# Seven-product form for six pairs in the down projection, and another queue order in the convolution stage

## The chip, the cores and the metric

The kernel runs on one core of one Trainium2 chip. The metric is the device time of one execution in microseconds (us), as the median of several runs.

## The reference

Two trunk layers of a decoder work on 1024 prompt tokens and 8 x 8 sample tokens, 1088 in all, with a model width of 1024. Each layer has a mixer (layer 0: short convolution and latent attention with a paged cache; layer 1: a 31-tap convolution module and a spatial gating unit) and a feed-forward part of inner width 2816, everything in float32:

```python
def swiglu(h, wg, wu, wd):
    return (jax.nn.silu(h @ wg) * (h @ wu)) @ wd
...
        f = swiglu(h, p['w_ffn_gate'][l], p['w_ffn_up'][l], p['w_ffn_down'][l])
        x = x + g_f * rmsnorm(f, p['norm_ffn_post'][l])
```

## The kernel before, in words

**Three passes.** Activations lie transposed, 128 rows of a tile on partitions and tokens along the free axis in four quarters of Q = 272. Every float32 operand is split into a high part (a copy by ScalarE into fp32r) and a low part (the operand less the high part, by GpSimd or VectorE), and each product is three matmuls: high x high, high x low, low x high. One matmul is 128x128 weights on 272 tokens.

**The up projection** (`stage_tail`, class `Halves`). Block f (256 of the 2816 inner columns; f = 0 is done earlier in plain form, f = 1 to 10 here) has a gate batch (`mat` 0) and an up batch (`mat` 1), each with two units, n = 0 and 1, for the two halves of the tokens. A unit is one 2x2 block product in seven products instead of eight (`strassen`, L787, 12 matmuls each, 84 a unit). ScalarE copies product a out of its bank (`copy_a`, L1074; the fourth product j = 3 then goes to the same bank), VectorE adds the others to it (`add_b` to `add_21`), ScalarE makes the sigmoid, VectorE multiplies (`multiply`, L1663). In the up batch this gives the hidden values, which ScalarE and VectorE split (`hidden_high`, `hidden_low`, L1667); SyncE stores them to DRAM (`hid_spill`, `store_hid`, L653). The weights of the next batch are combined by VectorE (`part_sum`, L1616 to L1626) and split by ScalarE and GpSimd (`part_high` L1072, `part_low` L1421) during the last unit of a batch (`soon`). Each engine has its order written out by hand in its own `half(u)`.

**The down projection.** 22 row tiles of 128 inner rows are worked off in chunks of 2, 2, 4, 4, 4 and 6 (`CHUNKS`). A chunk makes 32 outputs (8 column tiles x 4 quarters; `down`, L828, three matmuls per row tile); VectorE takes each from its bank and adds it to `Y` (`take`, L1803 and L1806), in the last chunk `finish` (L1822), behind which the norm follows. Weights go through two raw buffers (`load_down`, L662), ScalarE and GpSimd split them (`down_high` L1280, `down_low` L1432), and the hidden rows come back from DRAM into `HS` (`load_hid`, L608).

**The convolution stage** (`stage_cd`, layer 1). Units n of 24 matmuls of the combined projection fill banks; ScalarE takes gates (L3845), VectorE the rest (`take_a`, L4172). Beside them the 31 taps are shared between VectorE (L4082) and the pair ScalarE (`product`, L3822) and GpSimd (`add`, L3997); the samples' taps are ScalarE's (`window_tap`, L3839) and are summed by VectorE (`reduce`, L4100). SyncE loads weight tiles (L3613), which ScalarE (L3807) and GpSimd (L3984) split.

Of the kernel before, what the change touches and what calls it, by code (L numbers as in the profile page):

```python
# [271 lines left out]
CHUNKS = ((0, 2), (2, 4), (4, 8), (8, 12), (12, 16), (16, 22))  # L272
# [10 lines left out]
class Halves:  # L283
# [44 lines left out]
    @staticmethod  # L328
    def held(u):

        return 8 + 4 * Halves.ups(u - 2) + 4 if u >= 4 else 0

    @staticmethod
    def hid_stores(f):

        return 2 * f


DOWN_ROWS = [f for f in range(2, 2 * NFG)] + [0, 1]
DOWN_SLOT = [0, 1, 2, 3, 4, 5, 8, 9, 6, 7, 1, 2, 0, 3, 8, 9, 4, 5, 1, 2, 6, 7]  # L340
NROWS = len(DOWN_ROWS)
FIRST_SLOT = (0, 1, 2, 5)


def stage_tail(c, HS, l, w_out, spill, hid_spill, nxt, out, ring, split, w_ahead):

# [9 lines left out]
    with Stage(nc) as cm:  # L356
# [25 lines left out]
        hid = hid_all[:, 2048:2048 + 8 * Q].rearrange("p (a f t) -> p a f t", a=2, f=2)  # L382

# [17 lines left out]
            nc, cm, "down_hi", "down_lo", "downs", "freed", "y_set", "f_squared", "f_added", "f_taken", "turned", "o_copied")  # L401
        first_out = sems(nc, cm, "first_out0", "first_out1")
# [3 lines left out]
        a_hi, a_lo, ahead_done, g_made, g_hi, g_lo, n_lo = sems(  # L406
            nc, cm, "ahead_hi", "ahead_lo", "ahead_done", "g_made", "g_hi", "g_lo", "next_lo")
# [127 lines left out]

        def hid_cols(k, t, q):

            if k == NCHUNK:
                return HS[:, :, t - CHUNKS[k][0], qs(q)]
            base = 2 * Q * (t // 4 % 2) + Q * (q % 2)  # L540
            return HS[:, :, 2 * (t % 4) + q // 2, base:base + Q]
# [59 lines left out]
        def load_hid(eng, k):  # L601

            lo, hi = CHUNKS[k]
            base = 2 * Q * (lo // 4 % 2)
# [6 lines left out]
        def load_last(eng, n):  # L611
# [3 lines left out]
            eng.wait_ge(hid_out, 16 * U.hid_stores(NFG - 1))  # L615
# [7 lines left out]
        def _(sp):  # L623
# [25 lines left out]

            def store_hid(u):  # L650
                m, f, mat, n = U.UNIT[u]
                sp.wait_ge(hid_lo, 8 + 4 * U.ups(u) + 4)
# [3 lines left out]
            def load_down(t):  # L656
                if t < 2:
                    sp.wait_ge(part_lo, NPROD * NBATCH)
                else:
                    sp.wait_ge(down_lo, t - 1)  # L660
# [3 lines left out]
            def load_x(p, q, i):  # L664
                n = 4 * q + i
                if p == 1 and n < 2:
                    sp.wait_ge(downs, DOWNS)
# [47 lines left out]
            for u in range(END):  # L715
# [9 lines left out]
                if u >= 1 and U.UNIT[u - 1][2]:  # L725
                    store_hid(u - 1)
            for t in range(2, 4):
                load_down(t)
            load_hid(sp, 1)
            store_hid(END - 1)  # L730
            for t in range(4, NROWS):
                load_down(t)
            for i in range(2):
                load_x(1, 0, i)
            sp.wait_ge(downs, DOWNS)
# [33 lines left out]
        def _(pe):  # L769
# [47 lines left out]
            def down(n, k, d, q):  # L817
# [5 lines left out]
                else:  # L823
                    pe.wait_ge(freed, n - NB6 + 1)
                lo, hi = CHUNKS[k]
# [64 lines left out]
            for k in range(NCHUNK):  # L890
                pe.wait_ge(down_lo, CHUNKS[k][1])
                for h in range(2):
                    pe.wait_ge(hid_in[k][h], 32)
                    for d in range(KD):
                        for q in range(2 * h, 2 * h + 2):
                            down(U.down(k, d, q), k, d, q)

# [47 lines left out]
        def _(act):  # L945
# [136 lines left out]
            def sigmoid(u, i):  # L1082
# [6 lines left out]
                else:  # L1089
                    act.wait_ge(taken, 5 * u + 2 + i)  # L1090
                act.activation(gate_buf(u, i), product_out(u, i), ACT.Sigmoid).then_inc(sig_done, 1)

            def hidden_high(u, i):
                act.wait_ge(muls, 4 * u + i + 1)
                if i == 0 and U.ups(u):
                    act.wait_ge(hid_out, 16 * U.ups(u))
# [3 lines left out]
                act.activation(hid_part(0, i), gate_buf(U.gate_of(u), i), ACT.Copy).then_inc(hid_hi, 1)  # L1100

# [33 lines left out]
            def half(u):  # L1135
# [3 lines left out]
                def finish(i):  # L1139
                    if mat:  # L1140
                        hidden_high(u, i)
                    else:
                        sigmoid(u, i)

# [16 lines left out]
                if soon and not mat:  # L1161
                    part_high(m + 1, 4)
                finish(2)
                finish(3)
                if soon:
                    part_high(m + 1, 5)
                    part_high(m + 1, 6)
                first_beside(u, 4)
# [93 lines left out]
            def down_high(t):  # L1262
# [5 lines left out]
                elif t < 6:  # L1268
                    act.wait_ge(prod, NPROD * (END - 1) + 5)
                elif t < 8:  # L1270
                    act.wait_ge(prod, NPROD * END)
                    act.wait_ge(muls, 4 * END)
# [3120 lines left out]
```

## Time and profile before

| | |
|---|---|
| median of 3 runs | 2953.28 us |
| lowest, highest | 2952.49, 2963.64 us |
| the profiled execution | 2956.03 us |
| its span, first to last instruction | 2954.1 us |
| mean granted clock of TensorE | 0.978 of full |
| moved by DMA in the span | 377.86 MB, mean 128 GB/s |

In a row of a group, busy time comes before the bar and idle time in front of the group behind it, with what ended it. PE is TensorE's matmul side, DVE VectorE, ACT ScalarE, POOL GpSimd, SP SyncE; an engine's name with a q is its queue, which issues DMAs.

### The profile page before, as it was taken

Reading aid. Unit: us, or ns where it says so; the run is one execution under the profiler, and the core shown is the slowest. Engines: PE = TensorE matmul, PEld = TensorE weight load, DVE = VectorE, ACT = ScalarE, POOL = GpSimd, SP = SyncE. Lnnn points to the kernel's source line nnn. Section 1 sums busy time; section 2 is a strip of 40 time slices with the busy share of each in tenths; the row PEclk is TensorE's granted clock in tenths of the full one; section 3 lists DMA queues with packets and bytes.
Section 4 is the critical chain, followed back from the end, with each engine's and each line's share of the span. In section 5 each row is a group of like instructions: output and inputs, shape, how many; then the busy total and the mean of one; then the engine's idle time right before and its main releaser. Section 6 shows DMA issues by size and latency. Waiting matters only on the chain. (4 is left out here: it accounts for less than half of the span.)

```text
span 2954.1 us, 60048 instructions
## 1 busy us (share of the span) xinstructions
PE 2784.7 (94%) x24793; PEld 2537.0 (86%) x24793; DVE 1754.9 (59%) x3047; ACT 1073.2 (36%) x2144; POOL 1203.6 (41%) x823
## 2 busy tenths in 40 slices
PE   5999999999998989999999998888989999999997
PEld 4887766666668989999999988878988999999996
DVE  4342245588874776666652278886486666664235
ACT  4511026622224643333321045765454333331012
POOL 2411137733315634444442134875544444443111
PEclk8999989999999999999999999999999999999999
DMA  8546400087753312232365233101332222346322
GB/s 300 204 159 219 142 20 4 32 286 272 275 186 96 120 52 104 101 106 94 113 234 182 75 114 109 43 27 53 89 104 82 101 106 93 114 147 239 126 100 91
DMA packets 232394, 377.86 MB, mean 128 GB/s; under 512 B 14522, under 2 KB 155195, under 8 KB 223668
## 3 DMA queue, kind: packets, MB, share of 16 engines
q1 hardware_dynamic: 200108, 253.95, 25.7%
q0 software_dynamic: 11776, 75.50, 7.1%
q10 hardware_dynamic: 20240, 44.57, 4.1%
q8 instruction: 198, 3.24, 0.4%
q14 instruction: 72, 0.59, 0.1%
HBM read 298.71 MB, written 73.28 MB: 126 GB/s over the span
## 5 line engine op out<-in xcount | busy, mean ns | idle before, releaser
L812 PE MATMUL ps<-HS,w_split 128*128 128x272 f32 x1920 | 272.5, 292 | 22.3 <-ACT sg L1080 10.1
L812 PEld LDWEIGHTS ps<-HS,w_split 128*128 128x128 f32 x1920 | 253.0, 190 | 28.2 <-ACT sg L1080 15.2
L828 PE MATMUL ps<-HS,w_ring 128*128 128x272 f32 x1920 | 272.9, 288 | 0.0
L828 PEld LDWEIGHTS ps<-HS,w_ring 128*128 128x128 f32 x1920 | 253.7, 189 | 0.0
L2392 PEld LDWEIGHTS ps<-HS_in,w_split 128*128 128x128 f32 x1728 | 223.3, 191 | 27.2 <-issue 16.4
L1806 DVE TENSOR_TENSOR Y<-Y,ps 128x272 f32<-128x272 f32 x256 | 112.1, 438 | 224.7 <-PE ps L828 224.7
L2392 PE MATMUL ps<-HS_in,w_split 128*128 128x272 f32 x1728 | 234.3, 294 | 8.5 <-DVE HS_in L2612 8.4
L1421 POOL TENSOR_TENSOR w_split<-w_raw,w_split 128x512 fp32r<-128x512 f32 x120 | 170.5, 1434 | 155.7 <-ACT w_split L1072 155.7
L783 PE MATMUL ps<-HS,w_ring 128*128 128x272 f32 x1296 | 170.9, 292 | 8.7 <-DVE HS L1730 3.8
L783 PEld LDWEIGHTS ps<-HS,w_ring 128*128 128x128 f32 x1296 | 166.5, 190 | 11.3 <-issue 8.4
L1421 POOL TENSOR_TENSOR w_ring<-w_raw,w_ring 128x512 fp32r<-128x512 f32 x40 | 61.6, 1540 | 269.8 <-ACT w_ring L1072 269.8
L3653 PE MATMUL ps<-HS,w_ring 128*128 128x272 f32 x1008 | 134.8, 296 | 12.2 <-DVE Y L4172 6.3
L3653 PEld LDWEIGHTS ps<-HS,w_ring 128*128 128x128 f32 x1008 | 131.6, 194 | 14.0 <-DVE Y L4172 6.6
L1421 POOL TENSOR_TENSOR hid<-w_raw,hid 128x512 fp32r<-128x512 f32 x80 | 105.3, 1337 | 90.0 <-ACT hid L1072 90.0
L812 PE MATMUL ps<-HS,w_ring 128*128 128x272 f32 x960 | 133.9, 289 | 4.6 <-DVE sg L1672 4.6
L812 PE MATMUL ps<-w_ring,w_split 128*128 128x272 f32 x960 | 135.5, 291 | 0.7 <-DVE sg L1672 0.7
L812 PE MATMUL ps<-HS,hid 128*128 128x272 f32 x960 | 133.4, 288 | 1.2 <-DVE sg L1636 1.2
L812 PEld LDWEIGHTS ps<-HS,w_ring 128*128 128x128 f32 x960 | 126.0, 188 | 5.0 <-DVE sg L1672 5.0
L812 PEld LDWEIGHTS ps<-w_ring,w_split 128*128 128x128 f32 x960 | 127.5, 191 | 1.2 <-DVE sg L1672 1.2
L1417 POOL TENSOR_TENSOR Y<-Y,x_part 128x544 f32<-128x544 f32 x52 | 82.3, 1589 | 113.0 <-DVE Y L1539 94.3
L812 PEld LDWEIGHTS ps<-HS,hid 128*128 128x128 f32 x960 | 125.2, 188 | 1.7 <-DVE sg L1636 1.7
L3122 POOL TENSOR_SCALAR work<-work,softmax 128x128 f32<-128x128 f32 (+7 forms) x64 | 109.8, 1725 | 39.0 <-DVE softmax L3069 38.7
(521 smaller groups left out, 6366.2 us busy)
## 6 DMA issues: line engine op xcount, KB each, us to landing
hid_spill<-hid SPq DMA_DIRECT2D x40, 1088.0 KB, 7.3
w_mod_half<-w_mod_in SPq DMA_DIRECT2D x40, 1024.0 KB, 6.5
HS<-hid_spill ACTq DMA_DIRECT2D x32, 1088.0 KB, 10.4
w_raw<-w_ffn_gate_in SPq DMA_DIRECT2D x44, 512.0 KB, 3.9
w_raw<-w_ffn_up_in SPq DMA_DIRECT2D x44, 512.0 KB, 4.4
w_raw<-w_ffn_down_in SPq DMA_DIRECT2D x44, 512.0 KB, 4.3
x_part<-x_spill SPq DMA_DIRECT2D x54, 272.0 KB, 3.0
x_spill<-Y SPq DMA_DIRECT2D x12, 1088.0 KB, 5.6
```

The source lines that it names most:

```text
L783: ins = pe.matmul(bank(n), wt[:, a, k, :], HS[:, e, k, qs(q)], start=(k == 0 and j == 0), stop=(k == KD - 1 and j == 2))
L812: ins = pe.matmul(psum(U.banks(u)[b]), part_slot(j, a)[:, k, :], token_part(n, j, e)[:, k, :], start=(j < 3 and k == 0 and i == 0), stop=( ...
L828: ins = pe.matmul(down_bank(n), slots[DOWN_SLOT[t]][:, a, d * P:(d + 1) * P], hid_cols(k, t, q)[:, e, :], start=(t == lo and j == 0), stop ...
L1417: pool.tensor_tensor(y, y, xc[:, 2 * (i % 2):2 * (i % 2) + 2, :], ALU.add).then_inc(x_added[p], 1)
L1421: pool.tensor_tensor(part_slot(j, 1), part_from(j), part_slot(j, 0).bitcast(F32), ALU.subtract).then_inc(part_lo, 1)
L1806: dve.tensor_tensor(Y[:, d, qs(q)], Y[:, d, qs(q)], down_bank(n), ALU.add).then_inc(freed, 1)
L2392: ins = pe.matmul(bank(n), wt[:, a, k, :], HS[:, e, k, qs(q)], start=(k == 0 and j == 0), stop=(k == KD - 1 and j == 2))
L3122: pool.tensor_scalar(pr[u % 3][:, 0:n], pr[u % 3][:, 0:n], st[u % 4][:, 3:4], None, ALU.mult).then_inc(normed, 1)
L3653: ins = pe.matmul(bank(n)[:, 0:Q], weights(slot(t), a, k), HS[:, e, k, qs(q)], start=(k == 0 and i == 0), stop=(k == KD - 1 and i == 2))
```

## The change

**Down projection.** `CHUNKS` are now 2, 2 and 6 tiles in plain form (tiles of f = 1, 2, then 9, 10 and 0). The 12 tiles of f = 3 to 8 (`PAIRS`) are worked off between the second and the last chunk in seven-product form: `NPASS` = 6 passes, one for each two pairs and token half, of seven products; a product has 4 banks and sums both row halves. The weights of a pair are combined by VectorE (`row_sums`) and GpSimd (`row_difference`) and split into 128x512 blocks (`row_high`, `row_low`). VectorE adds each product in two pieces of 128x544 to `Y` or to a shared sum (`add_product`), which is added to three quarters of the result at the end (`merge`). All token loads move from ACT's queue to SP's.

**Up projection.** For f = 3 to 8 the token side needs four more combinations of each unit's hidden values (`hidden_sums` on VectorE, `sums_high` on ScalarE, `sums_low` on GpSimd), stored to a new DRAM tensor (`store_sums`). They are made one block later, beside the gate units of the next block. One of the four parts of the hidden values isn't split any more.

**Convolution stage.** SyncE loads weight tiles 4 and 5 ahead of the spatial weights and the constants; in the first part ScalarE splits weights and makes window taps ahead of the tap products, and GpSimd splits ahead of its adds; VectorE's first `reduce` comes two units later.

```diff
-CHUNKS = ((0, 2), (2, 4), (4, 8), (8, 12), (12, 16), (16, 22))
+CHUNKS = ((0, 2), (2, 4), (4, 10))
...
+PAIRS = tuple(range(3, NFG - 2))
+NPASS = len(PAIRS)
@@ SyncE @@
+            def load_pair(m):
+                for u in range(2):
+                    if m == 0:
+                        sp.wait_ge(down_lo, 3 + u)
+                    else:
+                        sp.wait_ge(part_lo, NPROD * (NBATCH + m))
+                    t = 2 * PAIRS[m] + u
+                    sp.dma_start(raw[u][:, :], wd_d[t * P:(t + 1) * P, :]).then_inc(part_in[u], 16)
...
             for t in range(2, 4):
                 load_down(t)
+            sp.wait_ge(prod, S0)
             load_hid(sp, 1)
             store_hid(END - 1)
-            for t in range(4, NROWS):
+            load_pair(0)
+            load_pair(1)
+            sp.wait_ge(hid_out, 16 * U.stores(END))
+            sp.wait_ge(sum_out, 32 * NPASS * 2)
+            for h in range(2):
+                load_tokens(0, h)
+            load_pair(2)
+            for p in (1, 2):
+                for h in range(2):
+                    load_tokens(p, h)
+            for p in range(3, NPASS):
+                load_pair(p)
+                for h in range(2):
+                    load_tokens(p, h)
@@ TensorE @@
+            def halved(p, i):
+                f = NPROD * p + i
+                k, n = p // 2, p % 2
+                pe.wait_ge(part_lo, NPROD * (NBATCH + 2 * k + 1) + i + 1)
+                if i % 4 == 0:
+                    pe.wait_ge(tokens_in[n][i // 4], 32 * k + 32)
+                for d in range(KH):
+                    if f >= 2:
+                        if d % 2 == 0:
+                            pe.wait_ge(products_added, 2 * (f - 2) + d // 2 + 1)
@@ ScalarE, half(u) @@
                 finish(3)
                 if soon:
                     part_high(m + 1, 5)
                     part_high(m + 1, 6)
+                if late is not None and n:
+                    sums_high(late, (0, 1, 2, 3))
@@ VectorE, half(u) @@
+                if late is not None:
+                    hidden_sums(late, (0, 1))
                 add_b(u)
                 first_beside(u, 0)
                 add_e(u)
+                if late is not None:
+                    hidden_sums(late, (2, 3))
...
+                if late is not None:
+                    hidden_sums(late + 1, (0, 1, 2, 3))
+                if mat and f in PAIRS:
+                    for i in (0, 1, 3):
+                        hidden_low(u, i)
@@ VectorE, down projection @@
+                        if (k, h, d) == (1, 0, 0):
+                            row_sums(0)
+                        if (k, h, d) == (1, 1, 6):
+                            row_sums(1)
...
+            sums_at = {(0, 0): 2, (1, 3): 3, (2, 4): 4, (3, 4): 5}
+            for p in range(NPASS):
+                for i in range(NPROD):
+                    for u in range(2):
+                        add_product(p, i, u)
+                    if (p, i) in sums_at:
+                        row_sums(sums_at[p, i])
+                    if (p, i) == (NPASS - 1, 1):
+                        merge(0)
+            merge(1)
@@ GpSimd @@
+            for m in range(NPASS):
+                row_low(m, 0)
+                row_low(m, 1)
+                row_difference(m, 0)
+                row_low(m, 2)
+                row_difference(m, 1)
+                for i in range(3, NPROD):
+                    row_low(m, i)
@@ stage_cd, SyncE @@
-            load(2)
-            load(3)
+            for t in range(2, 6):
+                load(t)
@@ stage_cd, ScalarE @@
+                if n < NV:
+                    for t in range(4, 12):
+                        if hi_slot[t] == n:
+                            to_hi(t)
+                    for m in range(windows_by(n - 1), windows_by(n)):
+                        window_tap(m)
                 for m in range(products_by(n - 1), products_by(n)):
                     product(m)
@@ stage_cd, VectorE @@
-                    if n == (8 * j + 14 if j < KA - 1 else NV + 6):
+                    if n == (16 if j == 0 else 8 * j + 14 if j < KA - 1 else NV + 6):
                         reduce(j)
```

## Rows read from the trace of the kernel before

**Rows 1.** The page, part 1: busy us, share of span, instructions.

```profile
PE 2784.7 (94%) x24793; PEld 2537.0 (86%) x24793; DVE 1754.9 (59%) x3047; ACT 1073.2 (36%) x2144; POOL 1203.6 (41%) x823
```

**Rows 2.** Windows: length, busy us (count) of each engine, PEclk, DMA share, GB/s.

```profile
2355.00:2398.00 43.00, 42.49 (x339) 42.27 (x337) 28.32 (x53) 15.49 (x34) 19.53 (x14) 1.00 0.29 102
...
2663.00:2677.00 14.00, 14.00 (x114) 14.00 (x113) 9.54 (x23) 0.00 (x0) 0.00 (x0) 1.00 1.04 411
2693.00:2733.00 40.00, 40.00 (x322) 40.00 (x321) 14.13 (x33) 5.87 (x6) 14.31 (x6) 1.00 0.59 202
```

**Rows 3.** The chain that ended last: start us, us, what.

```profile
2357.11 34.93 PE ps L812 x276
...
2653.13 212.82 PE ps L828 x1698
```

**Rows 4.** Timeline, one up block (layer 1): start, us, engine, line, what, idle before.

```profile
2356.68 0.37 ACT L1080 ACTIVATE sg<-ps 128x272 f32<-128x272 f32 x1
...
2357.11 1.77 PE L812 MATMUL ps<-HS,w_split 128*128 128x272 f32 x12 [0.51 <-ACT sg L1080]
...
2364.37 0.44 DVE L1663 TENSOR_TENSOR x_square<-x_square,sg 128x272 f32<-128x272 f32 x1 [0.50 <-ACT x_square L1091]
...
2365.22 0.69 DVE L1616 TENSOR_TENSOR w_sum<-w_raw,w_raw 128x512 f32<-128x512 f32 x1 [0.41 <-DMA w_raw<-w_ffn_up_in]
...
2365.83 0.68 DVE L1618 TENSOR_TENSOR w_raw<-w_raw 128x512 f32<-128x512 f32 x1
2365.94 1.72 POOL L1421 TENSOR_TENSOR w_ring<-w_raw,w_ring 128x512 fp32r<-128x512 f32 x1 [6.88 <-ACT w_ring L1072]
...
2367.98 0.44 DVE L1636 TENSOR_TENSOR sg<-sg,ps 128x272 f32<-128x272 f32 x1 [1.07 <-PE ps L812]
2368.33 0.68 DVE L1622 TENSOR_TENSOR w_raw<-w_sum,w_raw 128x512 f32<-128x512 f32 x1
...
2374.05 1.77 DVE L1626 TENSOR_TENSOR w_raw<-w_raw,w_raw 128x512 f32<-128x512 f32 x1
...
2376.54 1.14 ACT L1072 ACTIVATE hid<-w_raw 128x512 fp32r<-128x512 f32 x2
...
2377.59 0.38 ACT L1080 ACTIVATE sg<-ps 128x272 f32<-128x272 f32 x1
...
2378.29 1.66 PE L812 MATMUL ps<-HS,w_split 128*128 128x272 f32 x12
```

**Rows 5.** Timeline, start of the down projection, layer 1.

```profile
2652.97 47.23 PE L828 MATMUL ps<-HS,w_ring 128*128 128x272 f32 x375
...
2655.76 1.39 ACT L1100 ACTIVATE hid<-Y 128x272 fp32r<-128x272 f32 x4 [9.32 <-DMA hid_spill<-hid]
...
2667.08 0.53 SPq L653 DMA_DIRECT2D hid_spill<-hid  x1
...
2678.01 0.44 DVE L1806 TENSOR_TENSOR Y<-Y,ps 128x272 f32<-128x272 f32 x1 [0.30 <-PE ps L828]
```

**Rows 6.** Groups by form, one up block: count, then busy us, mean ns, idle.

```profile
L1663 DVE TENSOR_TENSOR Y<-Y,sg 128x272 f32<-128x272 f32 x7 | 5.3, 752 | 1.9 <-ACT Y L1091 1.5
...
L1663 DVE TENSOR_TENSOR Y<-Y,ps 128x272 f32<-128x272 f32 x2 | 0.9, 438 | 1.7 <-ACT Y L1091 1.6
...
L1421 POOL TENSOR_TENSOR w_split<-w_sum,w_split 128x512 fp32r<-128x512 f32 x2 | 2.6, 1300 | 0.0
```

**Rows 7.** Groups by form over the down projection of layer 1.

```profile
L1432 POOL TENSOR_TENSOR w_ring<-w_raw,w_ring 128x1024 fp32r<-128x1024 f32 x8 | 19.1, 2406 | 52.8 <-ACT w_ring L1280 52.8
...
L1830 DVE TENSOR_TENSOR x_square<-x_square,square 128x544 f32<-128x544 f32 x8 | 6.0, 750 | 1.4 <-DVE Y L1822 0.9
```

**Rows 8.** The page, part 6: DMA issues, KB each, median us to landing.

```profile
hid_spill<-hid SPq DMA_DIRECT2D x40, 1088.0 KB, 7.3
...
w_raw<-w_ffn_down_in SPq DMA_DIRECT2D x44, 512.0 KB, 4.3
```

**Rows 9.** Timeline: first up block of layer 0, then the convolution stage.

```profile
1060.09 1.77 PE L812 MATMUL ps<-HS,w_ring 128*128 128x272 f32 x12 [2.29 <-DVE sg L1672]
...
1072.53 3.06 PE L812 MATMUL ps<-HS,w_split 128*128 128x272 f32 x12 [4.92 <-POOL w_split L1421]
...
1836.41 1.06 ACT L3807 ACTIVATE w_ring<-w_raw 128x1024 fp32r<-128x1024 f32 x1 [7.05 <-DMA w_raw<-w_in_cd_in]
...
1862.94 2.22 DVE L4100 TENSOR_REDUCE Y<-v_tok 128x64 f32<-128x1984 f32 x1 [8.37 <-ACT v_tok L3839]
...
1869.18 8.73 PE L3653 MATMUL ps<-HS,w_ring 128*128 128x272 f32 x48 [6.33 <-DVE Y L4172]
```

**Rows 10.** Windows of 2 us behind the 6.33 us wait.

```profile
1869.00:1871.00 2.00, 1.82 (x8) 1.82 (x9) 2.00 (x8) 1.50 (x5) 0.77 (x1) 0.50 0.03 8
1871.00:1873.00 2.00, 2.00 (x11) 2.00 (x11) 2.00 (x4) 2.00 (x8) 0.00 (x0) 0.50 0.91 247
1873.00:1875.00 2.00, 2.00 (x12) 2.00 (x12) 2.00 (x5) 2.00 (x6) 0.54 (x1) 0.59 0.02 7
1875.00:1877.00 2.00, 2.00 (x19) 2.00 (x17) 2.00 (x4) 2.00 (x6) 1.81 (x1) 1.00 0.00 0
```

**Rows 11.** Waits of DVE in the convolution stage: us, times, longest.

```profile
DVE Y L4088 <- POOL conv_part L3997: 9.3, 3, 6.3
```

More of the change, by code:

```diff
@@ L1100, in hidden_high, with sums_high @@
                 act.activation(hid_part(0, i), gate_buf(U.gate_of(u), i), ACT.Copy).then_inc(hid_hi, 1)
+            def sums_high(u, parts):
+                n = U.UNIT[u][3]
+                for x in parts:
+                    act.wait_ge(sum_made, 4 * U.summed(u) + x + 1)
+                    if n and x == 0:
+                        act.wait_ge(sum_out, 32 * U.summed(u))
+                    act.activation(sum_high(SUM_ROW[x]), sum_raw(n, x), ACT.Copy).then_inc(sum_hi, 1)
             def first_sigmoid(f, q):
@@ L1139, in finish @@
                 def finish(i):
-                    if mat:
+                    if mat and not (f in PAIRS and i == 2):
                         hidden_high(u, i)
-                    else:
+                    elif not mat:
                         sigmoid(u, i)
+                late = u - 2 if u >= 2 and U.UNIT[u - 2][2] and U.UNIT[u - 2][1] in PAIRS else None
                 copy_a(u)
@@ L1162, in half @@
                     part_high(m + 1, 4)
+                if late is not None and not n:
+                    sums_high(late, (0, 1))
                 finish(2)
+                if late is not None and not n:
+                    sums_high(late, (2, 3))
                 finish(3)
@@ L1663, in multiply, with hidden_sums @@
                 dve.tensor_tensor(buf, buf, product_out(u, i), ALU.mult).then_inc(muls, 1)
+            def hidden_sums(u, parts):
+                b11, b22, b12, b21 = (gate_buf(U.gate_of(u), i) for i in range(4))
+                n, made = U.UNIT[u][3], U.summed(u)
+                for x in parts:
+                    if x == 0:
+                        dve.wait_ge(muls, 4 * u + 4)
+                        if n and made >= 2:
+                            dve.wait_ge(sum_lo, 4 * (made - 1))
+                        elif not n and made:
+                            dve.wait_ge(sum_out, 32 * made)
+                    if x >= 2:
+                        dve.wait_ge(sum_made, 4 * made + x)
+                    a, b = ((b12, b11), (b22, b12), (b22, sum_raw(n, 0)), (b21, sum_raw(n, 2)))[x]
+                    dve.tensor_tensor(sum_raw(n, x), a, b, ALU.subtract).then_inc(sum_made, 1)
             def hidden_low(u, i):
-                dve.wait_ge(hid_hi, 8 + 4 * U.ups(u) + i + 1)
+                x = i - 1 if U.UNIT[u][1] in PAIRS and i == 3 else i
+                dve.wait_ge(hid_hi, 8 + U.lows(u) + x + 1)
                 dve.tensor_tensor(hid_part(1, i), gate_buf(U.gate_of(u), i), hid_part(0, i).bitcast(F32), ALU.subtract
@@ L1700, in half @@
                 soon = u == U.LAST[m] and m + 1 < NBATCH
+                late = u - 2 if u >= 2 and not n and U.UNIT[u - 2][2] and U.UNIT[u - 2][1] in PAIRS else None
                 if soon:
@@ L4031, in _ @@
             for n in range(NS):
-                for m in range(products_by(n - 1), products_by(n)):
-                    add(m)
                 if n == 6:
@@ L4038, in _ @@
                         to_lo(t)
+                for m in range(products_by(n - 1), products_by(n)):
+                    add(m)
                 if n == NV + 5:
```

272 lines of the change are left out of this document (217 added, 55 removed).

## The prediction

> **What bounds the kernel now.** I read the page first: TensorE (PE) is busy 94% of the span, all others at most 59% [rows 1]. So a matmul taken out counts in full, unless something else is then late. Next the windows: in one 43 us block of the up projection PE is busy 42.5 us and VectorE (DVE) only 28.3; in the down projection PE is busy in all of 40 us, DVE in 14 [rows 2]. The chain of waits gives PE's real rate, which busy sums hide because matmuls overlap: 1698 matmuls of the down projection in 212.82 us, 0.1253 us each, 276 of the up projection in 34.93 us, 0.1266 each [rows 3]. The down projection has no PE wait at all. Last the timeline of one up block, for how far each helper is from making PE wait, and the waits of the convolution stage.
>
> **Matmuls taken away.** Twelve of the 22 row tiles leave the plain form: 12 x 32 outputs x 3 = 1152 matmuls per layer become 6 passes x 7 products x 4 banks x 2 row halves x 3 = 1008. That is 144 per layer, 288 in all, x 0.1253 = **-36.1 us** [rows 3]. A product (24 matmuls) lasts 3.0 us, a pass 21.1 us.
>
> **Up projection: work added beside PE.** For each of six blocks per layer (twelve in all) DVE gets 8 subtractions of 128x272 and loses 2, ScalarE (ACT) and GpSimd (POOL) get 8 each. Busy shares leave room for all of it; the order does not. In a gate unit with n = 1, ACT converts weight parts 5 and 6 and goes straight on to the copy of product a of the next unit, which ends at 2377.97; PE starts the product that needs it at 2378.29, where a start that does wait follows the copy's end by 0.05 us, as at 2357.11 [rows 4]. The slack is 0.27 us. The change puts four conversions of sums between the two: four such in a row took 1.39 us [rows 5], so they push the copy back by 1.35, so PE waits **1.1 us**. That part has no cover. The first of the four also waits until the sums of unit n = 0 are stored; they leave near 2366 and at 7.3 us to landing [rows 8] are out before 2377, so this adds nothing; if it were late, the copy and PE would be late by as much.
> Ahead of it, on DVE, four late subtractions stand between the last multiply of unit n = 0 (2364.37) and the sums of weights, which ACT, POOL and then the same copy follow as one chain. Four cost 4 x 0.42 = 1.7 us; DVE waits 1.07 us for PE inside that stretch [rows 4], which covers so much: 0.6 us is left. Third, POOL. DVE operations with both inputs in SBUF are stretched while POOL works, those with one input in PSUM aren't: in one block the same multiply took 0.75 us against 0.44, and of the weight sums L1622 takes 0.68 and L1626, on as many elements, 1.77 [rows 4, 6]. POOL's subtraction of a 128x512 part takes 1.3 us [rows 6], and the sums add eight shorter ones. I bound this between 0 and one and a half us per block and take 0.7.
> The sum is 1.1 + 0.6 + 0.7 = 2.4 us a block, x 12 = **+28.8 us**, bounds 12 x 1.1 = 13 and about 12 x 4.
> For that third term the Trainium skill (SBUF — State Buffer, section "SBUF: two separate sides") says that VectorE and GpSimd take a shared pair of ports as an exclusive lock for a whole instruction when VectorE has two SBUF inputs. By that rule a late subtraction could wait out a whole POOL instruction more than once; the 1.77 us row agrees with a lock, being 0.68 and most of a POOL instruction of 1.3, and the full price of it is rival B.
>
> **Down projection: weights late at the second swap.** Times from the end of the up projection, Z = 2652.97 in layer 1. The last hidden store leaves at Z+14.1 [rows 5]; pair 0 is loaded behind it. DVE sums pair 0 after chunk 0 (32 takes; the first take of chunk 1 is at Z+25.0 [rows 5]), done about Z+26.5. POOL then has 8 operations before pair 0 is free; a 128x1024 one takes 2.41 us here [rows 7], so 1.3 for half and 10.5 together: Z+37. Pair 1 is loaded (4.3 us to landing in the median [rows 8], about 5 for two), its sums are held by DVE's order to the 28th take of chunk 1, Z+45.5, done Z+47, and POOL needs 8 more operations: Z+58. Only then SyncE (SP) issues pair 2, which lands near Z+63. But DVE's order has the sums of pair 2 right behind product 0 of pass 0, at Z+52. So DVE stands from there until Z+64.7. PE starts pass 0 at Z+48.2 (its first four token rows, 2.2 MB, queue behind pair 1 and at 411 GB/s [rows 2] land near Z+47), works through products 1 and 2 on its second set of banks, and at Z+57.2 needs product 1 added: it waits **7.7 us**. The behind-standing instructions are all adds of products. After a wait of 6.33 us PE ran at the lower clock, 0.50 of full speed, for over 4 us, so that 48 matmuls took 8.73 us and not 6.0 [rows 9, 10]; after 2.29 us 12 matmuls took the usual 1.77 us, after 4.92 us 3.06 [rows 9]. So I add 2.6 us per layer. Later pairs are loaded and summed at least one product before use by the same working. For the sums after pass 5 and the last weight tile I add 1 us. Together 11.3 us, x 2 = **+22.6 us**, bounds 2 x 3 and 2 x 15.
>
> **What is hidden.** Per pass DVE adds 14 pieces of 128x544 at about 0.75 us [rows 7], 10.5 of 21.1 us. Transfers per pass: seven token rows in two parts, 2 x 7 x 544 x 4 B x 128 = 3.9 MB, and 1.05 MB of weights, so 235 GB/s; the rows show 411 GB/s in this stage [rows 2]. The stores of hidden sums go to a queue that moves 102 GB/s in an up block [rows 2]. SP's order there puts each weight load ahead of them. If the cover were gone, see rival C.
>
> **Convolution stage.** Now ACT stands 7.05 us for a weight tile whose load sits behind small constant loads on SP, window taps come last in ACT's order, DVE's reduction waits 8.37 us for them, and behind it the two takes that free PE's banks: PE waits 6.33 us and then runs slow, together 8.9 us [rows 9, 10]. The change loads two tiles earlier, moves the taps ahead of the products and the reduction behind both takes. What is next late is the convolution's own chain: in this stage DVE waits 9.3 us for POOL's sums of tap products in three places [rows 11], and these stay. I take **-8.0 us**, bounds -2 and -13.
>
> **The sum.** -36.1 + 28.8 + 22.6 - 8.0 = +7.3 us. Against the profiled execution, 2956.0 us (its span 2954.1), that is 2963.3; this execution was 2.7 us above the median of the three runs, 2953.3, so I predict **2960.6 us**.
>
> **The rivals.** *A, the matmuls win.* Speaks for it: no engine but PE is near full. The late subtractions fall into DVE's gaps and only ACT's 1.1 us a block remains (+13); pass 0 starts later for its tokens, so that the swap costs 3 us and no clock, +1 for the rest (+8); convolution -10. -36.1 + 13 + 8 - 10 = -25: 2928 us. Against it: DVE's order is fixed and POOL's 8 operations have no shorter row. Chance 0.26.
> *B, locked out.* In the up projection each late subtraction that meets a POOL instruction waits for its end: 1.1 (ACT) + 0.6 + one whole POOL instruction, 1.3 + a weight sum stretched from 0.68 to 1.77, 1.1 + a stretched multiply, 0.5 = 4.6 us a block, x 12 = 55. -36.1 + 55 + 22.6 - 8 = +33.5: 2987 us. It decides from (36.1 - 22.6 + 8 + 14.8)/12 = 3.0 us a block. For it: both stretched forms stand in the rows [rows 4, 6]. Against it: in the block shown the first weight sums go unstretched, 0.69 and 0.68, though POOL works beside them [rows 4]. Chance 0.22.
> *C, transfers.* If the token rows came at the stage's mean of 202 GB/s [rows 2], a pass would last 4.95 MB / 202 = 24.5 us, +3.4 x 12 = +41, less the swap's 22: 2980 us. That figure is a demand, not a limit, so chance 0.04.
> The forecast, with anything within 0.5%, gets 0.48.
>
> **Numbers.** A measurement here can tell about 0.5%, 14.8 us, from no change, so faster means under 2938.5 and slower over 2968. Faster: A, 0.26. Same: 0.48. Slower: B and C, 0.26. The range must leave out at most 0.2: 2930 to 2986, from A's edge to B's. Both signs hold much; the forecast's own range is 2945 to 2975, mostly from the block term (0.6 us a block is 7 us).
>
> **What would show each step.** The chain has the down projection's matmuls at 0.125 us each. In each of twelve up blocks PE shows one new wait of 2 to 3 us at the fourth product of the up unit n = 0, released by ACT's copy (L1080 now); 1.1 alone means A, over 3 B. In each layer one PE wait of about 8 us about 57 us into the down projection, released by DVE, with DVE itself idle for a transfer of down weights, and a low clock behind it. In the convolution the 6.33 us wait is gone. I am wrong if the new waits are missing (then near 2920 to 2930), if PE waits at pass starts for tokens, or if later pairs are late too.

## The result, and the profile after

| | before | after |
|---|---|---|
| median of 11 runs | 2957.25 us | 2969.78 us |
| lowest, highest | 2952.49, 2963.64 us | 2965.01, 2975.12 us |
| ratio, 95% interval | | 1.0041 [1.0033, 1.0048] |
| profiled execution, its span | 2956.03, 2954.1 us | 2975.12, 2973.0 us |
| mean granted clock of TensorE | 0.978 | 0.970 |
| moved by DMA | 377.86 MB | 417.98 MB |

The change costs 12.5 us, 0.4%. The interval lies above 1, so the loss is real, but it is within the 0.5% that I had called "same". The profiled executions stand 19.1 us apart: the one of after lies 5.3 us above its median, that of before 1.2 below. So rows say where time goes, and medians say how much in all.

Part 1 of the page of after answers to [rows 1]: 288 matmuls fewer, VectorE (DVE), ScalarE (ACT) and GpSimd (POOL) with 116, 46 and 152 us more work, yet all far from full.

```profile
PE 2775.8 (93%) x24505; PEld 2517.7 (85%) x24505; DVE 1870.6 (63%) x3131; ACT 1118.7 (38%) x2276; POOL 1355.9 (46%) x1003
```

Where the time went is read by the start of each stage on TensorE (PE) in the two timelines, both from the span's start:

| stretch | before | after | difference |
|---|---|---|---|
| to the first seven-product unit, layer 0 | 1060.1 | 1061.6 | +1.5 |
| up projection, layer 0 | 441.5 | 453.4 | +11.9 |
| from there to the convolution's first unit | 317.8 | 312.3 | -5.5 |
| convolution stage | 236.9 | 237.9 | +1.0 |
| to the up projection of layer 1 | 154.5 | 155.2 | +0.6 |
| up projection, layer 1 | 442.1 | 454.9 | +12.8 |
| to the end | 301.1 | 297.7 | -3.4 |

The matmuls taken away are worth more than the two down rows show, and the up projection pays for the rest. Its chain of waits in after, which answers to [rows 3] (start us, us, what):

```profile
2366.83 4.80 PE ps L947 x36
...
2374.91 0.72 DVE Y L1886 x2
...
2377.52 0.68 DVE w_sum L1824
2379.50 0.61 DVE w_raw L1830
2380.73 0.62 ACT w_split L1232
...
2387.61 0.62 ACT hid L1232 x2
2388.65 1.37 ACT Y_r L1270 x4
2390.36 13.86 PE ps L947 x108
...
2435.39 13.84 PE ps L947 x108
```

Block starts are 2390.36 and 2435.39, then 2480.33: 44.98 us a block against 42.92 (2357.11 to 2400.03) before, +2.06, x 12 = 24.7 us, as the two rows of the table have it. In the kernel before, the chain of a block was PE for 34.93 us [rows 3] and left it once, at the end of the up batch, through the same kind of helpers:

```profile
2395.53 1.77 DVE w_raw L1626
...
2398.56 1.13 ACT hid L1072 x2
2400.03 34.93 PE ps L812 x276
```

Now it leaves PE a second time, at the end of the gate batch: to DVE's sums of hidden values (L1886), its sums of weights (L1824, L1830), ACT's conversions (L1232) and the four conversions of sums (L1270), and only then back. The timeline of the same block shows each step (it answers to [rows 4]):

```profile
2366.05 2.94 POOL L1588 TENSOR_TENSOR hid<-w_raw,hid 128x512 fp32r<-128x512 f32 x2 [2.51 <-ACT hid L1232]
2366.31 1.52 DVE L1886 TENSOR_TENSOR Y<-square,x_square 128x272 f32<-128x272 f32 x1
...
2374.84 2.76 DVE L1886 TENSOR_TENSOR Y<-Y 128x272 f32<-128x272 f32 x4
...
2376.01 1.30 POOL L1588 TENSOR_TENSOR w_ring<-w_raw,w_ring 128x512 fp32r<-128x512 f32 x1 [1.39 <-ACT w_ring L1232]
...
2387.61 1.14 ACT L1232 ACTIVATE hid<-w_raw 128x512 fp32r<-128x512 f32 x2
...
2388.65 1.37 ACT L1270 ACTIVATE Y_r<-Y 128x272 fp32r<-128x272 f32 x4
2389.93 0.38 ACT L1240 ACTIVATE sg<-ps 128x272 f32<-128x272 f32 x1
2390.36 1.78 PE L947 MATMUL ps<-HS,w_split 128*128 128x272 f32 x12 [1.57 <-ACT sg L1240]
```

PE waits 1.57 us for the copy L1240. The copy is late by the 1.37 us of L1270, and by as much again that DVE's chain brings: ACT comes to L1232 20.78 us behind the block's start (2366.83), where in before it was 19.43 us (2376.54 less 2357.11, [rows 4]). DVE's four late sums take 2.76 us, where in a kernel below two such pairs take 0.78 and 0.90. From the block's start to the product that waits, PE needs 23.53 us for 21.18 in before (2357.11 to 2378.29): the 1.57 us, two delays of 0.2 us in front of it, and about 0.1 us of slower start behind each. The other half of the block is 0.24 us shorter, 21.50 us for 21.74.

The waits of PE in the timeline of the down projection, layer 0 and layer 1, then the other engines and PE's clock in layer 1 (columns of the windows as in [rows 2]):

```profile
1564.75 0.62 PE L1049 MATMUL ps<-HS,w_wide 128*128 128x272 f32 x3 [1.49 <-POOL w_wide L1671]
...
1580.62 5.78 PE L1049 MATMUL ps<-HS,hid 128*128 128x272 f32 x24 [6.57 <-DVE Y L2073]
```

```profile
2725.33 0.61 PE L1049 MATMUL ps<-HS,w_wide 128*128 128x272 f32 x3 [1.75 <-POOL w_wide L1671]
...
2740.94 5.78 PE L1049 MATMUL ps<-HS,hid 128*128 128x272 f32 x24 [6.32 <-DVE Y L2073]
```

The other engines there:

```profile
2733.27 0.82 SPq L741 DMA_DIRECT2D w_raw<-w_ffn_down_in  x2
...
2738.34 1.22 DVE L2048 TENSOR_TENSOR w_sum_down<-w_raw,w_raw 128x512 f32<-128x512 f32 x1 [8.98 <-DMA w_raw<-w_ffn_down_in]
```

The windows behind the wait:

```profile
2740.00:2742.00 2.00, 1.06 (x5) 1.09 (x6) 2.00 (x5) 1.75 (x4) 1.04 (x1) 0.50 1.03 407
...
2744.00:2746.00 2.00, 2.00 (x10) 2.00 (x10) 0.72 (x1) 0.21 (x1) 1.86 (x2) 0.50 1.04 411
...
2748.00:2750.00 2.00, 2.00 (x18) 2.00 (x17) 0.72 (x1) 0.00 (x0) 1.87 (x2) 1.00 0.84 286
```

SyncE (SP) issues pair 2 at 2733.27, the weights land for DVE at 2738.34, and in between PE stands 6.32 us behind an add of DVE. The 24 matmuls behind it take 5.78 us, where the same kind takes 3.18 at the full clock: PE is granted 0.50 of full, the 1.2 GHz level, for some 6 us, then 2.4 GHz.

The convolution stage: waits of PE in its timeline and the waits of DVE (they answer to [rows 9, 11]):

```profile
1834.82 24.34 PE L3942 MATMUL ps<-HS,w_ring 128*128 128x272 f32 x192 [1.34 <-DVE Y L4465]
...
1873.12 7.80 PE L3942 MATMUL ps<-HS,w_ring 128*128 128x272 f32 x48 [4.40 <-DVE Y L4465]
...
1919.92 12.99 PE L4003 MATMUL ps<-w_ring,HS 128*64 128x256 f32 x96 [3.75 <-issue]
```

```profile
DVE Y L4381 <- POOL conv_part L4290: 17.4, 3, 7.5
```

PE's 6.33 us wait became 1.34 and 4.40, and DVE's wait for POOL's tap sums grew from 9.3 to 17.4 us: the stage is no shorter. DVE no longer waits 8.4 us for ACT's window taps, but 8.1 us more for POOL's sums.

### The profile page after: what moved, and what is told of

It reads as the page before. It is cut to its first block and busy times, and to the rows that moved or that the text cites. A ratio compares the mean times of both kernels' runs of the same rounds, so it can differ in the third digit from the quotient of the medians.

```text
span 2973.0 us, 60300 instructions
## 1 busy us (share of the span) xinstructions
PE 2775.8 (93%) x24505; PEld 2517.7 (85%) x24505; DVE 1870.6 (63%) x3131; ACT 1118.7 (38%) x2276; POOL 1355.9 (46%) x1003
## 2 busy tenths in 40 slices
DMA packets 280781, 417.98 MB, mean 141 GB/s; under 512 B 16826, under 2 KB 200507, under 8 KB 272052
## 5 line engine op out<-in xcount | busy, mean ns | idle before, releaser
L947 PE MATMUL ps<-HS,w_split 128*128 128x272 f32 x1920 | 275.0, 293 | 35.6 <-ACT sg L1240 22.9
L918 PE MATMUL ps<-HS,w_ring 128*128 128x272 f32 x1296 | 170.8, 292 | 8.9 <-DVE HS L1964 3.8
L918 PEld LDWEIGHTS ps<-HS,w_ring 128*128 128x128 f32 x1296 | 166.3, 190 | 11.6 <-issue 8.5
L965 PE MATMUL ps<-HS,w_ring 128*128 128x272 f32 x1152 | 159.2, 292 | 0.0
L965 PEld LDWEIGHTS ps<-HS,w_ring 128*128 128x128 f32 x1152 | 150.7, 190 | 0.8
L3942 PE MATMUL ps<-HS,w_ring 128*128 128x272 f32 x1008 | 133.6, 294 | 11.0 <-DVE Y L4465 5.7
L3942 PEld LDWEIGHTS ps<-HS,w_ring 128*128 128x128 f32 x1008 | 130.6, 192 | 12.6 <-DVE Y L4465 4.6
L947 PE MATMUL ps<-HS,w_ring 128*128 128x272 f32 x960 | 134.3, 289 | 4.6 <-DVE sg L1896 4.6
L2073 DVE TENSOR_TENSOR Y<-Y,ps 128x544 f32<-128x544 f32 x120 | 85.4, 719 | 82.0 <-PE ps L1049 81.9
L1232 ACT ACTIVATE w_split<-w_raw 128x512 fp32r<-128x512 f32 x120 | 74.2, 624 | 152.2 <-DVE w_raw L1830 132.0
L947 PEld LDWEIGHTS ps<-HS,w_ring 128*128 128x128 f32 x960 | 126.3, 189 | 5.0 <-DVE sg L1896 5.0
```

Of the source, the lines that this page charges most:

```text
L918: ins = pe.matmul(bank(n), wt[:, a, k, :], HS[:, e, k, qs(q)], start=(k == 0 and j == 0), stop=(k == KD - 1 and j == 2))
L947: ins = pe.matmul(psum(U.banks(u)[b]), part_slot(j, a)[:, k, :], token_part(n, j, e)[:, k, :], start=(j < 3 and k == 0 and i == 0), stop=( ...
L965: ins = pe.matmul(down_bank(n), slots[DOWN_SLOT[t]][:, a, d * P:(d + 1) * P], hid_cols(k, t, q)[:, e, :], start=(t == lo and j == 0), stop ...
L1232: act.activation(part_slot(j, 0), part_from(j), ACT.Copy).then_inc(part_hi, 1)
L2073: ins = dve.tensor_tensor(y, y, src, ALU.add)
L3942: ins = pe.matmul(bank(n)[:, 0:Q], weights(slot(t), a, k), HS[:, e, k, qs(q)], start=(k == 0 and i == 0), stop=(k == KD - 1 and i == 2))
```

## The experiments

Each was timed beside the kernel before on the same chip. The median of before was 2957.1 us beside the two parts apart, the copy first and the later sums; 2958.0 us beside both, the small sums, the split and the first tap sum; 2957.0 us beside the tokens; and 2951.9 us beside the short tap sums. Ratios and differences are to that median. Where a difference to after is given, it is to after's 2969.8 us above, which was not measured beside these runs, so it is good to about 1 us.

**The two parts apart.** First the kernel before with the new convolution stage alone, then the reverse: the kernel after with the old one.

```diff
-            load(2)
-            load(3)
+            for t in range(2, 6):
+                load(t)
...
-                    if n == (8 * j + 14 if j < KA - 1 else NV + 6):
+                    if n == (16 if j == 0 else 8 * j + 14 if j < KA - 1 else NV + 6):
```

> The kernel before with the convolution stage's new order alone. Theory of the prediction: the stage gains 8 us, so a ratio near 0.997. Rival, from the trace after: the reduction no longer waits for window taps, but the sum of the first channel block behind it in VectorE's order waits for GpSimd's adds of tap products instead (7.5 us where it was 0.9), so TensorE's wait only shrinks from 6.3 to about 4.4 us and is given back later in the stage: within 3 us of the kernel before.

> The change without its convolution part. If the convolution part is worth -8 us, this is about 20 us over the kernel before (ratio 1.007). If it is worth nothing, this is 11 to 13 us over it (1.004), with 24 us of new waits in the up projection, 36 us fewer in matmuls and about 23 us of waits and slow clock in the down projections.

Measured: the convolution part alone 2957.6 us, ratio 1.0001 [0.9992, 1.0009]; the seven-product part alone 2968.6 us, 1.0035 [1.0022, 1.0048], +11.5 us. So the new order is worth nothing, and the seven-product form carries the whole loss. In the trace the convolution stage alone takes 238.1 us (1822.02 to 2060.13), 1.2 more than in before. My -8.0 us was wrong.

**The copy ahead of the conversions.** ACT makes the four conversions of sums behind the next unit's copy of product a.

```diff
                 copy_a(u)
+                if u >= 3 and U.UNIT[u - 3][2] and U.UNIT[u - 3][3] and U.UNIT[u - 3][1] in PAIRS:
+                    sums_high(u - 3, (0, 1, 2, 3))
                 first_beside(u, 0)
...
-                if late is not None and n:
-                    sums_high(late, (0, 1, 2, 3))
```

> The change, with ScalarE's four conversions of the late sums of unit n = 1 moved behind its copy of product a in the next unit. Theory: the copy waits behind them for 1.3 us and has 0.27 us of slack, so a block of the up projection shrinks from 44.97 to about 43.9 us, 12 to 14 us in all (2956 to 2958 us). Rival (it is VectorE and GpSimd that are late, ScalarE would wait for them anyway): less than 0.3 us a block, under 4 us in all.

Measured: 2954.0 us, 0.9988 [0.9979, 0.9997], 15.8 us less than after. A block now takes 43.76 us (2381.88 to 2425.64), 1.2 less, x 12 = 14.6 us; in the trace the two up projections are 15.1 us shorter than in after. Waits of PE for the copy:

```profile
PE ps L947 <- ACT sg L1240: 8.7, 30, 0.5
```

They were 22.9 us in 25 places in after, and 10.1 us in 22 in before. The conversions cost what I had given them (1.1 us a block), and 0.84 us a block stay for other causes.

**The late sums made small.** DVE's four late subtractions of unit n = 1 work on 8 of 272 columns; the other columns of these sums are left out.

```diff
+                    w = 8 if n else Q
-                    dve.tensor_tensor(sum_raw(n, x), a, b, ALU.subtract).then_inc(sum_made, 1)
+                    dve.tensor_tensor(sum_raw(n, x)[:, 0:w], a[:, 0:w], b[:, 0:w], ALU.subtract).then_inc(sum_made, 1)
```

> The change, with VectorE's four late sums of unit n = 1 made on 8 of 272 columns, which leaves most of that part of the computation out (its four instructions, their semaphores and all that ScalarE and GpSimd do stay). It prices VectorE's share of a block's 2.03 us. Theory (prediction: 0.6 for the four in VectorE's order and 0.7 for one stretched by a GpSimd instruction): 1.3 us a block, 15 us in all, near 2955 us. Rival (ScalarE's order alone makes the wait): under 4 us in all.

Measured: 2957.3 us, 0.9998 [0.9989, 1.0007], 12.5 us less than after; four of five blocks of layer 1 take 43.66 to 43.68 us, the fifth 44.65 (its chain runs through a load of up weights). In the trace the two up projections are 13.2 us shorter than in after. The two cures by themselves take 1.2 and 1.3 of the 2.06 us: the copy's delay is DVE's part plus ACT's, and only both at once can take all of it.

**The sums of pair 2 later.** DVE sums pair 2 behind product 4 of pass 0 and not behind product 0.

```diff
-            sums_at = {(0, 0): 2, (1, 3): 3, (2, 4): 4, (3, 4): 5}
+            sums_at = {(0, 4): 2, (1, 3): 3, (2, 4): 4, (3, 4): 5}
```

> The change, with VectorE's sums of pair 2 behind product 4 of pass 0 and not behind product 0. Theory: VectorE stands 9 us for the load of the pair, TensorE 6.3 us for VectorE, and then runs at the lower clock; with the sums later both go: 6.3 + 2.6 = 8.9 us a layer, 17.8 us in all (about 2952 us). Rival (the pair's load or GpSimd's chain is the limit wherever the sums stand): the wait only moves to a later product or to the start of pass 2, under 5 us gained.

Measured: 2955.9 us, 0.9994 [0.9985, 1.0002], 13.9 us less than after. The chain of its layer 1 has no break over 0.1 us in 888 matmuls, and no low clock:

```profile
2714.93 39.38 PE ps L1049 x312
2754.39 72.64 PE ps L1049 x576
```

and its page of PE's waits has only these two lines for the passes:

```profile
PE ps L1049 <- issue: 3.8, 2, 1.9
...
PE ps L1049 <- DVE Y L2073: 2.6, 2, 1.3
```

312 matmuls take 39.38 us and 576 take 72.64, 0.1261 each. The weights were late only for an add that stood behind them, not for a matmul. The 13.9 us is less than the 18.1 us of wait and clock (6.57 + 6.32 + 2 x 2.6). Of the 4 us between, the traces account for about half: the two down rows of the table are 304.3 and 289.3 us here, 16.3 us shorter than in after, and the waits at the start of pass 0 grew from 1.49 and 1.75 to 1.9 us each.

**Both, and then the late sums split.** First both edits together; then besides these DVE makes two of the four late sums at once and the other two in the next unit, behind the first weight sums.

```diff
                 if soon:
                     part_sum(m + 1, 1)
+                if n and u >= 2 and U.UNIT[u - 2][2] and U.UNIT[u - 2][1] in PAIRS:
+                    hidden_sums(u - 2, (2, 3))
...
                 if late is not None:
-                    hidden_sums(late + 1, (0, 1, 2, 3))
+                    hidden_sums(late + 1, (0, 1))
```

> The change with both edits: ScalarE's late conversions behind its copy, and VectorE's sums of pair 2 behind product 4. The two waits lie in different stages, so if each was rightly named the gains add: 15.8 + 13.9 = 30 us under the change, near 2940 us, 17 us under the kernel before. If one only uncovers the other's stage limit, less than 20 us.

> As e5_both, and VectorE's third and fourth late sum of unit n = 1 stand behind the sum of weight part 1 in unit n = 1 and not at the end of unit n = 0. Theory: there VectorE has a gap of 1.56 us before it multiplies, and the weight chain is no longer behind them: of the 0.84 us a block that e3_copy_first left, 0.5 to 0.8 go, 6 to 10 us in all under e5_both. Rival (the chain through the multiplies and part 5 is what is late, not the weight chain): nothing gained.

Measured: both 2942.2 us, 0.9948 [0.9934, 0.9962]; split 2929.2 us, 0.9900 [0.9885, 0.9915]. The first two gains add (27.6 us below after, 15.8 + 13.9 = 29.7 by themselves), the split gives 13 more by the medians where 10 was left in the blocks, and in the traces its two up projections are 8.8 us shorter than with both edits and 0.9 us longer than in before. The chain of the split kernel has blocks of 43.0 us in the mean of four (2368.72 to 2540.76), as before, and the timeline shows the four late sums as two pairs:

```profile
2368.72 13.84 PE ps L947 x108
...
2411.77 13.84 PE ps L947 x108
```

```profile
2398.40 0.78 DVE L1886 TENSOR_TENSOR Y<-Y 128x272 f32<-128x272 f32 x2
...
2402.70 0.90 DVE L1886 TENSOR_TENSOR Y<-Y 128x272 f32<-128x272 f32 x2
```

This version beats both kernels: 28.7 us, 1.0%, under before. It keeps the convolution stage's new order, and there its trace is no better than before (239.5 us for 236.9); the split without that order was not run.

**Tokens first.** The split kernel, with the tokens of pass 0 ahead of the weights of pair 1 on SP.

```diff
-            load_pair(1)
             sp.wait_ge(hid_out, 16 * U.stores(END))
...
                 load_tokens(0, h)
+            load_pair(1)
```

> The kernel with both sums moved and split (2929.2 us), and in the down projection the tokens of pass 0 issued on the queue ahead of the weights of pair 1 instead of behind them. In the kernels that make the token sums of pass 0 later, the first product of the stage still waits 1.9 us in each layer, for the tokens, whose loads stand behind two weight stores. Theory (the wait is for the tokens' landing): it goes, 2 x 1.9 = 4 us at most, 2925 us, and the waits at the start of both down projections drop out of the list of PE's waits. Rival (the two transfers share the queue's bandwidth, so the weights of pair 1 come later by what the tokens gain, and product 1 waits instead): 2929 us, no difference, with a wait of 1 to 2 us at the change from product 0 to product 1.

Measured: 2931.2 us, 0.9900 [0.9882, 0.9918], no difference. The rival has the time right, but not the place. Timelines of layer 1, the split kernel, then this one:

```profile
2693.37 0.61 PE L1049 MATMUL ps<-HS,w_wide 128*128 128x272 f32 x3 [1.66 <-POOL w_wide L1671]
```

```profile
2712.85 0.61 PE L1049 MATMUL ps<-HS,w_wide 128*128 128x272 f32 x3 [0.41 <-issue]
...
2732.81 0.62 PE L1049 MATMUL ps<-HS,w_wide 128*128 128x272 f32 x3 [1.69 <-DVE Y L2075]
```

and DVE in this one, just before the last of these:

```profile
2730.17 1.25 DVE L2050 TENSOR_TENSOR w_sum_down<-w_raw,w_raw 128x512 f32<-128x512 f32 x1 [4.31 <-DMA w_raw<-w_ffn_down_in]
```

The wait at the start of pass 0 is gone. Product 1, where the rival put the new wait, has none. The 0.41 us stands at the start of pass 1 and the 1.69 us in front of its last product, where the split kernel waits 0.41 us: there DVE stands for the load of pair 3 (4.31 us; 3.03 in the split kernel), with the adds behind it. It is the mechanism of pair 2 again, one pair later. Over both layers PE waits 6.7 us in the passes in place of 7.6.

**The convolution's first tap sum.** After, with DVE's first add of POOL's tap sum behind the takes of units 14 and 15.

```diff
-                    if m + 1 in steps_of[1:3]:
-                        finish(steps_of.index(m + 1) - 1)
+                    if m + 1 == steps_of[2]:
+                        finish(1)
...
+                if n == 15:
+                    finish(0)
```

> The change, with VectorE's sum of the first channel block in the convolution stage behind the takes of units 14 and 15, not ahead of them. Theory: this sum waits 7.5 us for GpSimd's adds, and so holds the takes and TensorE (4.4 us and a slow clock behind it), which ate the gain of the new order; with it behind, TensorE gains 4 to 7 us (2963 to 2966 us). Rival (the stage is paced by the chain of tap products on ScalarE and GpSimd, whatever TensorE does): under 2 us.

Measured: 2973.5 us, 1.0050 [1.0037, 1.0064], not less than after. The 4.40 us wait is gone, DVE waits for the tap sums as long as before, and PE waits later instead:

```profile
DVE Y L4381 <- POOL conv_part L4290: 16.9, 3, 7.0
```

```profile
1896.53 9.26 PE L3942 MATMUL ps<-HS,w_ring 128*128 128x272 f32 x72 [1.40 <-DVE Y L4465]
...
1918.96 13.75 PE L4003 MATMUL ps<-w_ring,HS 128*64 128x256 f32 x96 [5.46 <-DVE glu L4465]
```

The stage takes 238.9 us, against 237.9 in after and 236.9 in before. The wait taken from PE came back.

**POOL's tap sums made short, with either order.** GpSimd adds tap products on 64 columns and not on up to 1024; the sums of the other columns are left out. Once in the kernel before, once in that with the new order.

```diff
-                acc = pacc[j % 2][:, lo:hi]
-                pool.tensor_tensor(acc, acc, prod[a % 2][:, lo:hi], ALU.add).then_inc(pool_added, 1)
+                acc = pacc[j % 2][:, lo:lo + 64]
+                pool.tensor_tensor(acc, acc, prod[a % 2][:, lo:lo + 64], ALU.add).then_inc(pool_added, 1)
```

> The kernel before, with GpSimd's adds of tap products in the convolution stage done on 64 columns instead of up to 1024 (2.35 us each now); the sums of the other columns are left out. It is the base for the run beside it. Theory (POOL's tap sums pace the stage): the waits of DVE for these sums, 9.3 + 2.2 us in the kernel before, go; DVE's 8.4 us wait for window taps and PE's 6.3 us wait behind it stay, since they hang on a weight tile that lands late. Some 2 to 6 us below the kernel before: 2951 to 2955. Rival (ScalarE or the weight tiles pace it): no difference, 2957.

> The same short adds with the convolution stage's queues in the new order. Alone, that order was worth nothing (ratio 1.0001), with DVE waiting 17.5 us for POOL's tap sums where it waited 9.3. Theory (the order works, but the tap sums take back what it gives): with short adds it gives what I had predicted, 8 us below the run with the old order beside it (6.3 us of PE's wait and 2.6 of low clock), about 2945. Rival (another chain paces the stage): within 2 us of the run beside it, and the stage is again about 237 us long.

Measured: old order 2934.5 us, 0.9940 [0.9927, 0.9954]; new order 2930.5 us, 0.9924 [0.9909, 0.9940]. They are 17.4 and 21.3 us under the kernel before beside them, where I expected 2 to 6 and about 12 us. Groups of POOL's adds over the stage (busy us, mean ns), before and then with short adds:

```profile
L3997 POOL TENSOR_TENSOR conv_part<-conv_part,tap_product 128x512 f32<-128x512 f32 (+23 forms) x63 | 102.4, 1626 | 27.1 <-ACT tap_product L3822 21.1 <-POOL conv_part L3997 0.4
```

```profile
L3997 POOL TENSOR_TENSOR conv_part<-conv_part,tap_product 128x64 f32<-128x64 f32 x63 | 20.3, 323 | 77.5 <-ACT tap_product L3822 76.9
```

and, with short adds and the old order, PE's wait at the place where it was 6.33 us:

```profile
1862.62 7.84 PE L3653 MATMUL ps<-HS,w_ring 128*128 128x272 f32 x48 [2.41 <-DVE Y L4172]
```

The stage shrinks from 236.9 to 217.3 us (1818.81 to 2036.14) in the old order and to 217.1 (1820.80 to 2037.89) in the new. So the length of POOL's 63 adds, 102.4 us of its time, sets about 20 us of the stage. Windows over the stage show where they go, before and then with short adds in the old order (columns as in [rows 2]: length, then PE, weight loads, DVE, ACT, POOL):

```profile
1819.45:2056.35 236.90, 211.67 (x1519) 198.76 (x1519) 195.43 (x316) 151.28 (x302) 171.31 (x95) 0.95 0.17 48
```

```profile
1818.81:2036.14 217.33, 205.55 (x1519) 194.17 (x1519) 195.14 (x316) 148.80 (x302) 89.42 (x95) 0.98 0.19 53
```

| convolution stage, us | before | after | short, old order | short, new order |
|---|---|---|---|---|
| length | 236.9 | 237.9 | 217.3 | 217.1 |
| DVE busy | 195.4 | 195.3 | 195.1 | 195.4 |
| DVE waits for POOL's tap sums | 11.5 | 19.6 | 0.9 | 2.3 |
| DVE waits for ACT's window taps | 8.4 | 0 | 3.3 | 0 |
| DVE waits for PE's banks | 9.2 | 10.7 | 6.5 | 7.7 |

DVE is busy for the same 195 us in all four, so what shortens the stage is its waits. It also rules out a rival that I hadn't named, that the short adds help because they get in the way of DVE's own operations less. Only part of the gain is the wait for tap sums itself (10.6 us); the window taps come 5.1 us sooner too, since ACT's tap products ahead of them stood 23.4 us for POOL's adds in before and stand 2.6 us here. My theory that the new order would then give its 8 us fails by the trace: 0.2 us between the stages, since DVE's 3.3 us wait for window taps goes, but 2.6 us more for POOL and PE come. The rival's "about 237 us" fails too. The medians differ by 3.9 us with intervals that overlap; it stays open whether a few of them are real.

## Why the prediction was right, and where it was not

I predicted 2960.6 us, which is 7.3 us over the median of before's first three runs; over 11 runs each the medians differ by 12.5 us. The measured time is 9 us above the forecast and within its range; 4 of the 9 are that median of three, 2953.3 us, where 11 runs give 2957.3. Of the four terms of the sum three held and one did not. Part of the agreement is luck: the terms were off by +1.6, -4.1, +1.4 and +9.0 us, and the second hid half of the last.

- **Matmuls, -36.1 us.** The count is right. Each costs 0.1261 us in the seven-product passes (72.64 us for 576), not the 0.1253 of [rows 3]: 2016 x 0.0008 = 1.6 us that I had left out.
- **Up projection, +28.8 us.** The trace has 2.06 us a block, 24.7 in all. The place and the releaser are as written: a wait for ACT's copy at the fourth product of the up unit n = 0. Its size isn't: I had announced 2 to 3 us, and the row says 1.57; the rest of a block's cost lies in smaller delays in front of it. Of the three parts, ACT's 1.1 us measured 1.2 (copy ahead of the conversions). DVE's part, 0.6 + 0.7, measured 0.84 behind that cure and 1.3 by the small sums. Rival B, 4.6 us a block, would have decided from 3.0 us and isn't there. Its mechanism is: of a block's eight new subtractions three are stretched, at 2366.31 (1.52 us), 2368.45 (0.84) and 2376.13 (1.47), each beside a 128x512 instruction of POOL, while away from POOL two in a row take 0.78. For these rows an exclusive lock, as the Trainium skill has it (SBUF — State Buffer, section "SBUF: two separate sides"), is a fair description. The price per block was small because only the last of the three stands in the chain to the copy. What I had held against rival B was misread: of the two "unstretched" weight sums [rows 4] the first ended at 2365.91, before POOL began at 2365.94, and the second had begun at 2365.83; it was POOL's instruction that was stretched, to 1.72 us from 1.30.
- **Down projection, +22.6 us.** The swap went as worked out. With Z = 2675.3, pair 2 was to land near Z+63 and PE to stand from Z+57.2: DVE starts its sum at Z+63.0, PE stands from Z+59.3. It is 6.32 us in layer 1 and not 7.7, since PE came to the place 2.1 us later, mostly because pass 0 started 1.75 us late, and was released 0.7 us later, at Z+65.6; in layer 0 it is 6.57 us behind a start 1.49 us late. These two late starts, for tokens as the tokens-first run shows, I had only as a part of rival A, and had named as a sign that I am wrong; that the sum of the stage still fits is again luck, 1.3 us too much in the swap and 1.6 too little at the start. The clock is 2.6 us a layer, as from [rows 9, 10]: 5.78 less 3.18. With 1.31 us at the merge a layer costs 12.0 us, 24.0 in all. No later pair made PE wait. The later sums confirm the place, with 13.9 us by the medians and 16.3 in the traces.
- **Convolution, -8.0 us.** This is the step that failed. I had named what is next late, DVE's waits for POOL's tap sums [rows 11], and then let them "stay" at 9.3 us. They grew by 8.1 us, to 17.4, and took what the window taps gave, 8.4. They are not three waits beside the path but the pace of the stage, as the short adds show: -19.6 us for 82 us taken out of POOL. The new order put work of ACT and POOL ahead of the tap products and adds and took none away, and the stage takes 1.0 us more.

Put together on the trace: -36.1 + 1.6 + 24.7 + 24.0 + 1.0 = +15.2, where the table gives +18.9. The down rows of the table, -8.9, are 1.6 above the terms' -10.5, and +2.1 lies in stretches that the change doesn't touch. The 1.6 is within the scatter of one execution: the last row, 297.7 us in after, is 294.4 in the seven-product part alone and 294.8 in the first tap sum, which have the same down projection. With the failed term at zero my sum would have been +15.3 against a measured +12.5.

Rival A asked for a free swap, B for over 3 us a block, and C for passes that last 24.5 us for their transfers, where 168 matmuls at 0.1261 us take 21.2; none was so. That the form pays once it is ordered otherwise is what the split kernel shows: -28.7 us of the 34.5 that the matmuls give, with 7.6 us of waits left in the down projection.

## What to carry to other kernels

A row of helper work placed right in front of the one operation that frees the bottleneck's buffer costs its full time less the slack there (1.2 us of 1.37 here), however idle that engine is on average: put the freeing operation first and split the rest. Three new orders of the convolution stage's work only traded one wait for another, as 8.4 us for 8.1 here, and one change that took work out of a helper gave 20 us: before moving work about, look for the wait that grows when another is taken away, and ask which helper it hangs on. An in-order engine that waits for a load should have nothing queued behind it that the bottleneck needs soon: 6.5 us of wait cost 2.6 us of clock on top.

## What the hardware showed that I had not expected

After waits of 6.3 to 6.6 us PE was granted 0.50 of full clock for some 6 us. The same clock price had shown in [rows 10], so the size was foreseen. Shorter waits differ. Behind the 1.9 us wait at the start of pass 0 in the kernel with later sums 312 matmuls went at the usual rate. But in the convolution stage of after, a wait of 2.30 us was followed by the lower clock, where the same 48 matmuls behind a wait of 1.39 us in before had the full one and took 6.31 us:

```profile
2002.50 7.81 PE L3942 MATMUL ps<-HS,w_ring 128*128 128x272 f32 x48 [2.30 <-POOL w_ring L4277]
```

```profile
2004.00:2006.00 2.00, 2.00 (x10) 2.00 (x10) 0.24 (x1) 0.00 (x0) 2.00 (x2) 0.50 0.82 239
```

That wait cost 1.5 us on top of its own 2.30. The wait of 2.29 us in [rows 9], behind which 12 matmuls took the usual time, doesn't show that such waits are free.

The matmuls of the seven-product passes run 0.6% slower each at full clock than those of the plain form, 0.1261 us for 0.1253. Why is open. POOL's 63 adds of taps take 1626 ns in the mean on pieces of up to 1024 columns, 21 of them of 512, and still 323 on 64 columns.
